# A hybrid encoder trunk on eight cores: the sample tile's projections second, its output block ahead of the last tile's, and another order at both ends

## The chip, the cores and the metric

The program runs on the 8 NeuronCores of one Trainium2 chip. Every core runs the same program on its own share of the data, and no core waits for another. The metric is the device time of the slowest core, in microseconds (us). Engines are named as in the profile: PE (TensorE, matmuls), PEld (its weight loads), DVE (VectorE), ACT (ScalarE), POOL (GpSimd), SP (SyncE, which issues nearly all transfers) and the 16 DMA engines of a core.

## The reference

One layer, then a final norm (shapes: 32,768 prompt rows and 1,024 sample rows of 1,024 numbers, over all cores):

```python
hn = rmsnorm(h, g_mix)
hA, bA, cA, zA, vB, zB = split(hn @ w_in)          # 4 x 512 and 2 x 512 columns
u = cA * hA;  c = causal width-3 convolution of u + conv_b
yA = bA * c * silu(zA)
yB = ((trailing mean of vB over 2/4/8/16 frames - vB) @ pool_w[g]) * pool_scale * silu(zB)
h = h + concat(yA, yB) @ w_out
h = h + (p @ w_ple) * sigmoid(rmsnorm(h, g_ple) @ w_ple_gate)
y = rmsnorm(h, g_final)
```

Prompt streams start from zero history; the sample streams (32 frames each) start from the cached last 2 rows of u and 15 rows of v, and both return such rows as states.

## The kernel before

**Tiles.** A core has 8 prompt tiles of 512 rows, which follow each other in time, and one sample tile of 128 rows (4 streams of 32). `NPS` is 8, `NT` 9, and `SPOS` is the sample tile's place in the order of projections: last. A tile's rows are handled in blocks of 128: 4 per prompt tile, 1 for the sample tile, 33 in all; q numbers them.

**Projection units.** Unit n (0 to 35) is channel group c = n % 4 of tile n // 4. It makes six projections of the tile's normed, transposed rows `hnT`: h and c (lines 504 and 505), z and b (line 521, in the text "A 0 to 3") and v and z of the pooling part (line 529, "B"), each of 8 matmuls. A matmul has 512 columns for a prompt tile and 128 for the sample tile. ACT and DVE make the convolution from them (`u_copy`, `u_mul`, `conv0`, `taps`, `b_mul`), POOL the product `mix_a`; the window sums run on POOL (groups 3 and 2) or DVE (1 and 0), then `pooled` (DVE), `pool_mm` (PE) and `mix_b` (DVE). `pooled(n - 1)` and `mix_b(n - 1)` run in unit n.

**Output blocks.** Block q has `wout` (16 matmuls of 512 columns, in the unit that `w_at` names), `add_out` (DVE), `cast_h` and `square2` (ACT), a transpose, and one unit later (`g_at`) `gate` (16 matmuls) and `ple` (4), `tanh` (ACT), `gate_ple` (DVE), `add_gate` (POOL), `square3` (ACT), `final` (DVE) and the store. `wout(q)` of a tile runs during the projections of the next tile, so the last tile's blocks have only the sample tile's projections beside them. The buffer `th` is written by `square2`, `tanh` and `square3` alike.

**What a unit waits for.** Each engine has its own list in program order (`tensor_program`, `scalar_program`, `vector_program`, `gpsimd_program`, `sync_program`), joined by semaphores only. PSUM has 7 banks that are taken in turn (`use_bank`), and one more (`TR`) for transposes on PE. A row block is normed (`square1`, `stat1`, `pow1`, `scale1`) a unit ahead of its transpose; the transposes `n_transposes` and `o_transposes` run on PE for the early blocks, later ones by DMA (`n_by_dma`, `o_by_dma`).

**The start.** All weights come as float32, 512 KB a load, through nine staging buffers that are later the kernel's own (`yT[1]`, `th`, `gfin`, `pin`, `xo`), and are converted to bfloat16 by ACT, DVE or POOL. SP's list is in order: a load whose buffer isn't converted yet holds up every load behind it, input rows (`load_xn`, `load_xo`) included. A halo of 16 rows ahead of a core's first prompt row is projected as well (`hA`, `hB`).

Of the kernel before, what the change touches and what calls it, by code (L numbers as in the profile page):

```python
# [18 lines left out]
def build(NPS):  # L19
    NT = NPS + 1  # L20
    SPOS = NPS
# [35 lines left out]
    with es:  # L57
# [30 lines left out]
        th = sb("th0", [128, D], F32)  # L88
        UP = [sb(f"UP{c}", [128, 1, 2 + 512], F32) for c in range(4)]
        VP = [sb(f"VP{g}", [128, 1, 16 + 512], F32) for g in range(4)]  # L90
        US = [sb(f"US{c}", [128, 4, 2 + 32], F32) for c in range(4)]
        VS = [sb(f"VS{g}", [128, 4, 16 + 32], F32) for g in range(4)]
# [46 lines left out]

        def is_s(i):  # L140
            return i == SPOS
# [15 lines left out]
        def rows_of(q):  # L157

            i = tile_of[q]
            return None if is_s(i) else prompts.index(i) * 512 + (q - q0[i]) * 128  # L160

        def prompts_before(i):
            return len([t for t in prompts if t < i])

        NU = 4 * NT
        w_at, tr_at = {}, {}
        for i in range(NT):
            for j in range(nsub(i)):  # L170
                w_at[4 * (i + 1) + j] = q0[i] + j
                if i >= 1:
                    tr_at[4 * (i - 1) + j] = q0[i] + j
        g_at = {n + 1: q for n, q in w_at.items()}
        NALL = max(g_at) + 1
        norm_at = {}
        for n, q in tr_at.items():
            norm_at.setdefault(n if n < 4 else n - 1, []).append(q)
# [76 lines left out]
        def n_by_dma(q):  # L255
            return tile_of[q] >= 3

        def o_by_dma(q):
            return q0[1] <= q < q0[LAST]

        def n_dmas(r, q):

            return len([p for p in range(q) if p % 2 == r and n_by_dma(p)])

        def o_dmas(q):
            return len([p for p in range(q) if o_by_dma(p)])

        def o_on_pe(q):
            return len([p for p in range(q) if not o_by_dma(p)])
# [8 lines left out]
        def wait_hb_free(e, q):  # L278
            if o_by_dma(q - 1):
                e.wait_ge(d_to, 16 * o_dmas(q))  # L280
            else:
                e.wait_ge(pe_to, o_on_pe(q))
# [15 lines left out]
        use_tr(("halo", 0), (v_hT, 1))  # L298
        for n in range(NALL):
            c = n % 4  # L300
            if n < NU:
                use_bank(("A", n, 0), (a_u, n + 1))
                use_bank(("A", n, 1), (v_u, n + 1))
                if n == 0:
                    use_bank(("A", n, 2), (a_z, n + 1))
                    use_bank(("A", n, 3), (v_y, n + 1))
                if n < 4:
                    use_bank(("hA", n, 0), (a_hh, c + 1))
                    use_bank(("hA", n, 1), (v_hu, c + 1))
                if n >= 4 and n in tr_at and not n_by_dma(tr_at[n]):  # L310
                    use_tr(("N", tr_at[n]), (v_nT, tr_at[n] + 1))
            if n == NU:
                use_bank(("M", n - 1), (v_m, n))
            if n in g_at:
                q = g_at[n]
                for hf in range(2):
                    use_bank(("G", q, hf), (a_th, 2 * q + hf + 1))
                for hf in range(2):
                    use_bank(("P", q, hf), (v_gp, 2 * q + hf + 1))
            if n < NU:  # L320
                if n >= 1:
                    use_bank(("M", n - 1), (v_m, n))
                    use_bank(("A", n, 2), (a_z, n + 1))
                    use_bank(("A", n, 3), (v_y, n + 1))
            if n in w_at:
                q = w_at[n]
                for hf in range(2):
                    use_bank(("W", q, hf), (v_add, 2 * q + hf + 1))
            if n < NU:
# [4 lines left out]
                if n < 4 and n in tr_at:  # L334
                    use_tr(("N", tr_at[n]), (v_nT, tr_at[n] + 1))
# [932 lines left out]
```

## Time and profile before

| | |
|---|---|
| time before, median of 3 runs (lowest to highest) | 714.56 us (713.86 to 715.6) |
| the profiled execution's own time | 715.15 us |
| its span, slowest core (core 6) | 713.5 us, mean granted clock 0.967 |
| spans of the 8 cores | 700.8 to 713.5 us |
| PE busy over the span | 640.1 us (90%) |
| DVE, ACT, POOL busy | 340.7, 349.0, 273.5 us |
| moved by DMA | 92.02 MB, mean 129 GB/s |

The span is that from a core's first to its last instruction; 1.65 us of the execution's time lie outside it. Matmul ends are modelled, so a stretch of PE is best read from start to start.

### The profile page before, as it was taken

Reading aid. Unit: us, or ns where it says so; the run is one execution under the profiler, and the core shown is the slowest. Engines: PE = TensorE matmul, PEld = TensorE weight load, DVE = VectorE, ACT = ScalarE, POOL = GpSimd, SP = SyncE. Lnnn points to the kernel's source line nnn. Section 1 sums busy time; section 2 is a strip of 40 time slices with the busy share of each in tenths; the row PEclk is TensorE's granted clock in tenths of the full one; section 3 lists DMA queues with packets and bytes.
Section 4 is the critical chain, followed back from the end, with each engine's and each line's share of the span. In section 5 each row is a group of like instructions: output and inputs, shape, how many; then the busy total and the mean of one; then the engine's idle time right before and its main releaser. Section 6 shows DMA issues by size and latency. Waiting matters only on the chain.

```text
span 713.5 us, 11030 instructions; the slowest of 8 cores (700.8 to 713.5 us)
## 1 busy us (share of the span) xinstructions
PE 640.1 (90%) x3162; PEld 299.6 (42%) x3224; DVE 340.7 (48%) x590; ACT 349.0 (49%) x582; POOL 273.5 (38%) x311
## 2 busy tenths in 40 slices
PE   2868884899999999999999999999999999979873
PEld 1324431344444444444444444444444444444531
DVE  3266624445454554454445444555455544554532
ACT  4345505354555555555555555555555444444341
POOL 2043434252254226433643354434543354234321
PEclk9979997999999999999999999999999999999997
DMA  8988355822454544444253455443423222224301
GB/s 248 325 285 265 110 171 195 243 107 90 104 147 119 119 119 130 136 110 118 71 186 99 103 111 135 119 119 114 145 78 77 83 99 72 75 77 98 63 31 60
DMA packets 80042, 92.02 MB, mean 129 GB/s; under 512 B 60000, under 2 KB 60768, under 8 KB 79984
## 3 DMA queue, kind: packets, MB, share of 16 engines
q1 hardware_dynamic: 32464, 79.51, 33.9%
q10 hardware_dynamic: 47520, 11.80, 10.8%
q8 instruction: 28, 0.46, 0.3%
q14 instruction: 30, 0.25, 0.1%
HBM read 62.02 MB, written 17.48 MB: 111 GB/s over the span
## 4 chain that ended last, share of the span: by engine, by line
PE 78%; DMA 6%; issue 5%; POOL 3%; DVE 3%; ACT 2%; SPq 2%; another core or an unknown queue 0%; DVEq 0%; POOLq 0%; ACTq 0%
PE PB L391 41%; PE PB L463 16%; PE PB L448 13%; DMA xn<-xp 4%; PE PB L477 4%; PE PB L403 1%; POOL xo L992 1%; DMA hbT<-hb 1%; POOL woutb L996 1%; PE TR L410 1%; PE PB L435 1%; DMA xo<-w_gate 1%; DVE xo L751 1%; ACT hb L560 1%; ACT th L582 0%
## 5 line engine op out<-in xcount | busy, mean ns | idle before, releaser
L391 PE MATMUL PB<-hnT,winA 128*128 128x512 bf16 (+1 forms) x1104 | 242.3, 372 | 7.7 <-DVE tB L829 5.5
L941 POOL TENSOR_TENSOR st<-st,nh 128x1 f32<-128x1 f32 x99 | 56.6, 572 | 270.3 <-DVE st L719 145.6
L391 PEld LDWEIGHTS PB<-hnT,winA 128*128 128x128 bf16 x1120 | 106.8, 100 | 125.2 <-issue 15.8
L463 PE MATMUL PB<-wgb,hbT 128*128 128x512 bf16 x514 | 122.3, 389 | 9.2 <-DVE hbT L744 6.3
L391 PE MATMUL PB<-hnT,winB 128*128 128x512 bf16 (+1 forms) x567 | 119.3, 361 | 0.6
L448 PE MATMUL PB<-woutb,yT 128*128 128x512 bf16 x511 | 117.5, 379 | 1.5 <-DVE yT L840 0.8
L992 POOL TENSOR_TENSOR xo<-xo,th 128x1024 f32<-128x1024 f32 x33 | 77.6, 2352 | 52.2 <-DVE th L758 46.9
L463 PEld LDWEIGHTS PB<-wgb,hbT 128*128 128x128 bf16 x528 | 52.1, 100 | 72.9 <-issue 15.6
L391 PEld LDWEIGHTS PB<-hnT,winB 128*128 128x128 bf16 x576 | 53.7, 98 | 60.4
L448 PEld LDWEIGHTS PB<-woutb,yT 128*128 128x128 bf16 x528 | 51.5, 98 | 62.2 <-issue 0.9
L751 DVE TENSOR_TENSOR xo<-PB,xo 128x512 f32<-128x512 f32 x66 | 45.4, 691 | 66.3 <-PE PB L448 63.2
L589 ACT ACTIVATE th<-PB,st 128x512 f32<-128x512 f32 x66 | 45.1, 686 | 54.5 <-PE PB L463 43.9
L560 ACT ACTIVATE hb<-xo 128x512 bf16<-128x512 f32 x66 | 41.2, 628 | 43.6 <-DVE xo L751 43.2
L766 DVE SCALAR_TENSOR_TENSOR xo<-xo,st,gfin_sb 128x1024 f32<-128x1024 f32 x33 | 47.1, 1428 | 26.6 <-POOL st L941 26.6
L758 DVE SCALAR_TENSOR_TENSOR th<-th,PB 128x512 f32<-128x512 f32 x66 | 42.4, 683 | 33.7 <-PE PB L477 30.5
L594 ACT ACTIVATE th<-xo 128x1024 f32<-128x1024 f32 x33 | 34.9, 1058 | 48.1 <-POOL xo L992 48.1
L613 ACT ACTIVATE tA<-UP,prm_sb 128x512 f32<-128x512 f32 x32 | 26.0, 813 | 58.8 <-DVE UP L782 58.8
L800 DVE TENSOR_TENSOR tA<-PB,tA 128x512 f32<-128x512 f32 (+1 forms) x36 | 23.2, 646 | 59.3 <-PE PB L391 59.2
L782 DVE TENSOR_TENSOR UP<-PB,UP 128x512 f32<-128x512 f32 x32 | 22.1, 692 | 56.8 <-PE PB L391 55.8
L967 POOL TENSOR_TENSOR yT<-tA 128x512 bf16<-128x512 f32 (+1 forms) x36 | 43.2, 1200 | 12.2 <-DVE tA L800 12.2
L546 ACT ACTIVATE hn<-xn 128x1024 bf16<-128x1024 f32 x29 | 30.3, 1047 | 23.7 <-DMA xn<-xp 23.7
L619 ACT ACTIVATE tA<-PB 128x512 f32<-128x512 f32 (+1 forms) x36 | 20.1, 560 | 40.8 <-PE PB L391 40.8
(95 smaller groups left out, 567.7 us busy)
## 6 DMA issues: line engine op xcount, KB each, us to landing
xn<-xp SPq DMA_DIRECT2D x32, 512.0 KB, 5.9
xo<-xp SPq DMA_DIRECT2D x32, 512.0 KB, 3.7
yp<-xo SPq DMA_DIRECT2D x32, 512.0 KB, 2.9
xo<-w_in SPq DMA_DIRECT2D x9, 512.0 KB, 6.8
pin<-ppT SPq DMA_DIRECT2D x8, 512.0 KB, 5.2
yT<-w_in SPq DMA_DIRECT2D x6, 512.0 KB, 6.8
xo<-w_gate SPq DMA_DIRECT2D x6, 512.0 KB, 6.7
th<-w_in SPq DMA_DIRECT2D x3, 512.0 KB, 9.5
```

The lines of the kernel that those rows point to most:

```text
L391: mm = e.matmul(dst[:, 0:n], lhsT=wts[:, c, k, r * 128:(r + 1) * 128], rhs=src[:, k, 0:n], start=(k == 0), stop=(k == 7))
L448: mm = e.matmul(b[:, :], lhsT=yT[i % 2][:, k, j * 128:(j + 1) * 128], rhs=woutb[:, k, hf * 512:(hf + 1) * 512], start=(k == 0), stop=(k == 7))
L463: mm = e.matmul(b[:, :], lhsT=hbT[:, k, :], rhs=wgb[:, k, hf * 512:(hf + 1) * 512], start=(k == 0), stop=(k == 7))
L560: e.activation(out=hb[:, hf * 512:(hf + 1) * 512], in_=xo[:, q % NXO, hf * 512:(hf + 1) * 512], func=AF.Copy).then_inc(a_hb, 1)
L589: e.activation(out=th[:, hf * 512:(hf + 1) * 512], in_=bank("G", q, hf)[:, :], func=AF.Tanh, scale=st2[:, q:q + 1]).then_inc(a_th, 1)
L594: e.activation(out=th[:, :], in_=xo[:, q % NXO, :], func=AF.Square, accum_out=st3[:, q:q + 1]).then_inc(a_sq3, 1)
L751: e.tensor_tensor(out=x, in0=bank("W", q, hf)[:, :], in1=x, op=ALU.add).then_inc(v_add, 1)
L758: e.scalar_tensor_tensor(out=t, in0=t, scalar=1.0, in1=bank("P", q, hf)[:, :], op0=ALU.add, op1=ALU.mult).then_inc(v_gp, 1)
L766: e.scalar_tensor_tensor(out=x, in0=x, scalar=st3[:, q:q + 1], in1=gfin[:], op0=ALU.mult, op1=ALU.mult).then_inc(v_fin, 1)
L941: e.tensor_tensor(out=col, in0=col, in1=nh[:, :], op=ALU.pow).then_inc(done, 1)
L967: e.tensor_tensor(out=yT[i % 2][:, c, 0:T], in0=tA3[:, 0:T], in1=tA2[:, 0:T], op=ALU.mult).then_inc(g_ya, 1)
L992: e.tensor_tensor(out=x, in0=x, in1=th[:, :], op=ALU.add).then_inc(g_add, 1)
```

## The change

The sample tile becomes tile 1 of the projections (units 4 to 7), with buffers of its own for rows and results (`hnTS`, `yTS`); its histories lie in the part of the gate weights' buffer that is filled last. Output blocks get a numbering of their own, r, in the order tiles 0 to 6, sample, tile 7. The projections have no output block beside them in the sample tile; blocks 0 to 27 run two tiles (in projection order) behind their own, and blocks 28 to 32 after the last projections. At the start the halo's transposes come after unit 0's A projections, the weight conversions and the early loads are dealt out in another order, the eight cache loads stand ahead of unit 1's weights, and three convert steps of the gate weights wait for the sample tile to be done. At the end `square2` writes `hn` in place of `th`, and each engine has a loop of its own.

```diff
@@ -18,7 +18,7 @@
-    SPOS = NPS
+    SPOS = 1
...
+        hnTS = sb("hnTS", [128, 8, 128], BF16)
+        yTS = sb("yTS", [128, 8, 128], BF16)
...
+        SUV = wgb[:, 5:8, :].bitcast(F32).rearrange("p k n -> p (k n)")
...
+        otiles = prompts[:-1] + [SPOS, LAST]
+        o0 = [sum(nsub(t) for t in otiles[:m]) for m in range(NT + 1)]
+        oblock = [(m, i, j) for m, i in enumerate(otiles) for j in range(nsub(i))]
...
+        for r, (m, i, j) in enumerate(oblock):
+            w_at[4 * (m + 2) + j if m < NPS - 1 else NU + r - o0[NPS - 1]] = r
+        for i in range(2, NT):
+            for j in range(4):
+                tr_at[4 * (i - 1) + j] = q0[i] + j
+        tr_at[2] = q0[SPOS]
+        g_at = {n + 1: r for n, r in w_at.items()}
...
+            return tr_unit.get(q, 0) >= 10
+
+        def o_by_dma(r):
+            return 2 <= r < o0[NPS - 1] - 1
...
                     if n == 0:
                         proj_as_landed(n)
+                        e.wait_ge(a_hhn, 1)
+                        take_tr("halo", 0)
+                        transposes(hn[0], 0, 8, HALO).then_inc(pe_th, 1)
...
+                elif n in w_at:
+                    wout(w_at[n])
                 if n in g_at:
                     gate(g_at[n])
                     ple(g_at[n])
+                if 8 <= n <= NU:
+                    pool_mm(n - 1)
+                if 1 <= n < NU:
+                    for r in (2, 3):
+                        proj(take("A", n, r), winA, c, r, src, T, pe_a)
+                if 1 <= n < 8:
+                    pool_mm(n - 1)
...
+                if n == 8:
+                    e.wait_ge(v_c2, NS_DONE)
+                    e.wait_ge(v_pl, NS_DONE)
+                    e.wait_ge(d_states, 16 * 8)
                     for k in (5, 7):
                         convert(("gate", k), wgb[:, k, :], scale=prm[:, 8 + k:9 + k])
+            for n in range(NU, NALL):
+                if n > NU:
+                    square3(g_at[n - 1])
+                if n in w_at:
+                    cast_h(w_at[n])
+                    square2_end(w_at[n])
+                tanh(g_at[n])
+            square3(g_at[NALL - 1])
...
+            for n in range(NU, NALL):
+                copy_hbT(w_at[n - 1])
+                if n == NU:
+                    stat2(w_at[n - 1])
+                    pooled(n - 1)
+                if n in w_at:
+                    add_out(w_at[n])
+                if n > NU:
+                    stat3(g_at[n - 1])
+                    final(g_at[n - 1])
+                if n in w_at:
+                    stat2(w_at[n])
+                gate_ple(g_at[n])
+                if n == NU:
+                    mix_b(n - 1)
```

The rest of the difference moves conversions: `out` weights 0 to 3 are converted on POOL in unit 3 (before, all eight), 4 to 7 on DVE in units 4 and 5; gate weights 0 and 1 in unit 7, the others in unit 8 (before, all in unit 4); `ple` weights in unit 9 (before, 5). The third quarter of each unit's A weights goes with the fourth to ACT, and for n below 8 `pooled(n - 1)` stands ahead of `u_mul(n)` on DVE.

PE's list at the end of the program, before, from the last unit of the sample tile. `wgb` are the gate weights, `woutb` those of `wout`, `wpb` those of `ple`, `pwb` those of `pool_mm`, `TR<-idb,hb` a block's transposes, and `PB<-hnT` with 128 columns projections of the sample tile:

```order
L435 MATMUL PB<-tB,pwb 128x128
L391 MATMUL PB<-hnT,winA 128x128 x16
L448 MATMUL PB<-woutb,yT 128x512 x16
L391 MATMUL PB<-hnT,winB 128x128 x16
L410 MATMUL TR<-idb,hb 128x128 x8
L435 MATMUL PB<-tB,pwb 128x128
L463 MATMUL PB<-wgb,hbT 128x512 x16
L477 MATMUL PB<-wpb,pT 128x512 x4
L448 MATMUL PB<-woutb,yT 128x512 x16
L410 MATMUL TR<-idb,hb 128x128 x8
L463 MATMUL PB<-wgb,hbT 128x512 x16
L477 MATMUL PB<-wpb,pT 128x512 x4
```

And the end of PE's list in the change, from the last unit's B projections (`yTS` holds the sample tile's results):

```order
L410 MATMUL PB<-hnT,winB 128x512 x16
L429 MATMUL TR<-idb,hb 128x128 x8
L466 MATMUL PB<-woutb,yTS 128x512 x16
L481 MATMUL PB<-wgb,hbT 128x512 x16
L494 MATMUL PB<-wpb,pT 128x512 x4
L454 MATMUL PB<-tB,pwb 128x512
L429 MATMUL TR<-idb,hb 128x128 x8
L466 MATMUL PB<-woutb,yT 128x512 x16
L481 MATMUL PB<-wgb,hbT 128x512 x16
L494 MATMUL PB<-wpb,pT 128x512 x4
L429 MATMUL TR<-idb,hb 128x128 x8
L466 MATMUL PB<-woutb,yT 128x512 x16
```

Before, projections of the sample tile stood between the output work of the last prompt tile; now the end holds none, and is `wout` of a block, gate and `ple` of the block before it, and the transposes, five times over, with the sample tile's `wout` first.

PE's list where the second tile's projections begin, before (from the `wout` of unit 4 to the end of unit 5; `TR<-idb,hn` are transposes of norm'd rows):

```order
L448 MATMUL PB<-woutb,yT 128x512 x16
L391 MATMUL PB<-hnT,winB 128x512 x16
L410 MATMUL TR<-idb,hb 128x128 x8
L391 MATMUL PB<-hnT,winA 128x512 x16
L410 MATMUL TR<-idb,hn 128x128 x8
L463 MATMUL PB<-wgb,hbT 128x512 x16
L477 MATMUL PB<-wpb,pT 128x512 x4
L435 MATMUL PB<-tB,pwb 128x512
L391 MATMUL PB<-hnT,winA 128x512 x16
L448 MATMUL PB<-woutb,yT 128x512 x16
L391 MATMUL PB<-hnT,winB 128x512 x16
```

The same place in the change, from the start of unit 7, the sample tile's last, to the end of unit 8; `hnTS` holds the sample tile's rows:

```order
L410 MATMUL PB<-hnTS,winA 128x128 x16
L429 MATMUL TR<-idb,hn 128x128 x8
L410 MATMUL PB<-hnTS,winA 128x128 x16
L454 MATMUL PB<-tB,pwb 128x128
L410 MATMUL PB<-hnTS,winB 128x128 x16
L410 MATMUL PB<-hnT,winA 128x512 x16
L429 MATMUL TR<-idb,hn 128x128 x8
L454 MATMUL PB<-tB,pwb 128x128
L410 MATMUL PB<-hnT,winA 128x512 x16
L466 MATMUL PB<-woutb,yT 128x512 x16
L410 MATMUL PB<-hnT,winB 128x512 x16
L429 MATMUL TR<-idb,hb 128x128 x8
```

The second prompt tile followed the first at once; now the sample tile's units stand between them, and in unit 8 `pool_mm` is back ahead of the second pair of A projections, behind which it stands in units 1 to 7.

SP's list around the first output rows and the gate weights, before; `xn` are rows to be norm'd, `xo` rows of the output blocks or staged weights:

```order
L1073 DMA pin<-w_out 128x1024
L1073 DMA xo<-w_out 128x1024
L1049 DMA xo<-xp 128x1024
L1073 DMA xo<-w_gate 128x1024 x3
L1073 DMA gfin_sb<-w_gate 128x1024
L1061 DMA pin<-ppT 128x1024
L1040 DMA xn<-xp 128x1024
L1073 DMA xo<-w_gate 128x1024 x3
L1073 DMA gfin_sb<-w_gate 128x1024
L1073 DMA xo<-w_ple 128x1024 x2
```

And in the change (`sconv_s`, `spool_s` are the sample tile's states, kept in `wgb`):

```order
L1141 DMA xo<-w_out 128x1024
L1106 DMA xn<-xp 128x1024
L1141 DMA xo<-w_gate 128x1024
L1116 DMA xo<-xp 128x1024
L1141 DMA xo<-w_gate 128x1024 x2
L1141 DMA gfin_sb<-w_gate 128x1024
L1106 DMA xn<-xp 128x1024
L1127 DMA pin<-ppT 128x1024
L1141 DMA xo<-w_gate 128x1024 x2
L1106 DMA xn<-xp 128x1024
L1158 DMA sconv_s<-wgb 128x4x2
L1160 DMA spool_s<-wgb 128x4x15
```

One gate load now stands ahead of the output rows (`xo<-xp`), which no longer wait for all eight conversions on POOL, and the next input rows (`xn<-xp`) ahead of the inputs `pin<-ppT`.

## Rows read from the trace of the kernel before

**Rows 1.** The page: PE's busy tenths and GB/s moved in 40 slices of 17.8 us.

```profile
PE   2868884899999999999999999999999999979873
...
GB/s 248 325 285 265 110 171 195 243 107 90 104 147 119 119 119 130 136 110 118 71 186 99 103 111 135 119 119 114 145 78 77 83 99 72 75 77 98 63 31 60
```

**Rows 2.** Windows: us, PE, PEld, DVE, ACT, POOL busy (instructions), clock, DMA share, GB/s.

```profile
0.00:21.77 21.77, 4.34 (x40) 3.40 (x41) 7.73 (x17) 10.25 (x17) 4.51 (x10) 1.00 0.87 262
21.77:89.42 67.65, 54.99 (x320) 25.92 (x324) 37.09 (x79) 34.76 (x67) 22.42 (x27) 0.90 0.74 241
89.42:184.61 95.19, 79.12 (x376) 36.66 (x385) 43.60 (x69) 40.97 (x64) 35.24 (x39) 0.91 0.46 151
184.61:625.56 440.95, 438.30 (x2003) 199.53 (x2042) 216.05 (x350) 229.98 (x370) 182.69 (x205) 1.00 0.42 113
625.56:703.26 77.70, 63.34 (x431) 34.09 (x436) 33.78 (x72) 31.84 (x66) 25.78 (x29) 0.93 0.27 68
703.26:713.50 10.24, 0.00 (x0) 0.00 (x0) 2.39 (x4) 1.15 (x2) 2.88 (x2) 0.68 0.13 51
```

**Rows 3.** Timeline of PE from 640 us: start, us, instructions, idle before and releaser.

```profile
642.47 4.95 PE L463 MATMUL PB<-wgb,hbT 128*128 128x512 bf16 x15 [1.85 <-DVE hbT L744]
...
656.49 3.61 PE L463 MATMUL PB<-wgb,hbT 128*128 128x512 bf16 x15 [0.86 <-DVE hbT L744]
...
682.97 0.22 PE L435 MATMUL PB<-tB,pwb 128*128 128x128 bf16 x1 [2.21 <-DVE tB L821]
...
697.41 4.98 PE L463 MATMUL PB<-wgb,hbT 128*128 128x512 bf16 x16 [1.82 <-DVE hbT L744]
```

**Rows 4.** The page's groups of the output blocks: busy us, mean ns of one.

```profile
L992 POOL TENSOR_TENSOR xo<-xo,th 128x1024 f32<-128x1024 f32 x33 | 77.6, 2352 | 52.2 <-DVE th L758 46.9
...
L589 ACT ACTIVATE th<-PB,st 128x512 f32<-128x512 f32 x66 | 45.1, 686 | 54.5 <-PE PB L463 43.9
L560 ACT ACTIVATE hb<-xo 128x512 bf16<-128x512 f32 x66 | 41.2, 628 | 43.6 <-DVE xo L751 43.2
...
L758 DVE SCALAR_TENSOR_TENSOR th<-th,PB 128x512 f32<-128x512 f32 x66 | 42.4, 683 | 33.7 <-PE PB L477 30.5
```

**Rows 5.** Timeline of PE, the start.

```profile
21.48 0.36 PE L410 MATMUL TR<-idb,hn 16*128 16x16 bf16 x8 [3.22 <-ACT hn L662]
...
40.05 5.97 PE L391 MATMUL PB<-hnT,winA 128*128 128x512 bf16 x16 [0.23 <-issue]
...
144.14 1.10 PE L410 MATMUL TR<-idb,hb 128*128 128x128 bf16 x8 [3.04 <-ACT hb L560]
```

**Rows 6.** Timeline of DVE and ACT, weight conversions of unit 1; POOL, a window sum.

```profile
37.71 1.89 DVE L847 TENSOR_SCALAR winA<-yT,prm_sb 128x512 bf16<-128x512 f32 x2
...
38.38 1.32 ACT L646 ACTIVATE winA<-yT,prm_sb 128x512 bf16<-128x512 f32 x2
...
44.11 1.26 POOL L980 TENSOR_TENSOR sB<-sA 128x512 f32<-128x512 f32 x1
```

**Rows 7.** Timeline of SP and ACT ahead of the first gate.

```profile
95.40 0.33 SPq L1049 DMA_DIRECT2D xo<-xp  x1
...
99.27 0.69 SPq L1040 DMA_DIRECT2D xn<-xp  x1
...
111.12 1.06 ACT L546 ACTIVATE hn<-xn 128x1024 bf16<-128x1024 f32 x1 [16.37 <-DMA xn<-xp]
...
113.31 1.15 ACT L551 ACTIVATE hn<-xn,st 128x1024 bf16<-128x1024 f32 x1 [0.56 <-POOL st L941]
```

**Rows 8.** Timeline of POOL, DVE and ACT, operations of a sample unit.

```profile
640.14 1.47 POOL L980 TENSOR_TENSOR sA<-VS 128x184 f32<-128x184 f32 x1
...
641.85 0.28 DVE L782 TENSOR_TENSOR US<-PB,US 128x128 f32<-128x128 f32 x1
...
642.22 0.49 ACT L613 ACTIVATE tA<-US,prm_sb 128x128 f32<-128x128 f32 x1 [1.52 <-DVE US L782]
```

**Rows 9.** Window with cache loads, columns as in rows 2.

```profile
126.00:129.00 3.00, 2.74 (x13) 1.40 (x15) 1.82 (x4) 0.43 (x1) 0.03 (x1) 1.00 0.44 32
```

More of the change, by code:

```diff
@@ L906, in vector_program @@
-                if n == NU:
-                    mix_b(n - 1)
+                if n == 0:
+                    e.wait_ge(pe_th, 1)
+                    e.tensor_copy(out=hnTh[:], in_=TR[:, :].rearrange(
+                        "p (k t) -> p k t", k=8)[:, :, 0:HALO]).then_inc(v_hT, 1)
+                if 1 <= n < 8:
+                    pooled(n - 1)
+                if n < 4:
+                    halo_u(n)
+                u_mul(n)
+                if n >= 8:
+                    pooled(n - 1)
@@ L908, in vector_program @@
+                if n in tr_at and not n_by_dma(tr_at[n]):
+                    copy_hnT(tr_at[n])
+                if n < 3:
+                    convert_in(("in", n + 1, 0))
+                taps(n)
                 if n in g_at:
                     gate_ple(g_at[n])
-                if 1 <= n < NU:
+                if n >= 1:
                     mix_b(n - 1)
-                for q in norm_at.get(n, []):
-                    stat1(q)
+                if n in norm_at:
+                    stat1(norm_at[n])
@@ L1130, in sync_program @@
                 e.dma_start(out=VS[c][:, :, 1:16], in_=cpoolT[:, c, :, :]).then_inc(d_cache, 16)
+            load_in(1, 0, 6)
+            load_xn(4)
+            load_in(2, 0, 6)
+            load_in(3, 0, 4)
+            load_xn(5)
+            load_in(3, 4, 6)
+            for k in range(3):
+                load_stage(("out", k))
+            load_xn(6)
+            for k in range(3, 6):
+                load_stage(("out", k))
+            load_xn(7)
+            for k in range(6, 8):
+                load_stage(("out", k))
+            load_xn(8)
+            load_stage(("gate", 0))
+            load_xo(0)
+            for k in range(1, 4):
+                load_stage(("gate", k))
+            load_xn(9)
+            load_p(0)
+            load_stage(("gate", 4))
+            load_stage(("gate", 5))
+            load_xn(10)
+            for n in range(4 * SPOS, NS_DONE):
+                states(n)
+            load_stage(("gate", 6))
+            load_stage(("gate", 7))
+            load_stage(("ple", 0))
+            load_stage(("ple", 1))
             load_xo(1)
@@ L1133, in sync_program @@
             e.dma_start(out=gfin[:], in_=gfin_in).then_inc(d_gfin, 16)
-            for n in range(4, NALL):
-                i, c = n // 4, n % 4
-                if n < NU:
-                    for q in norm_at.get(n + 1, []):
-                        load_xn(q)
-                if n >= 6 and n - 2 in w_at:
+            for n in range(8, NALL):
+                if n + 1 in norm_at:
+                    load_xn(norm_at[n + 1])
+                if n >= 10:
                     store_y(w_at[n - 2])
```

377 lines of the change are left out of this document (174 added, 203 removed).

## The prediction, on record before the changed kernel ran

> **What bounds the kernel now.** I read the page's busy tenths first: PE is at 9 in nearly every slice but those at the two ends [rows 1]. Then windows cut where the work changes [rows 2]. From 184.61 to 625.56 us, units 8 to 31, PE is busy 438.30 of 440.95 us, 18.37 us a unit; a full unit has 85 matmuls of 512 columns (A 32, B 16, `wout` 16, gate 16, `ple` 4, `pool_mm` 1), so one takes 0.216 us. There other engines cost nothing. The time without full-clock PE work lies elsewhere: 21.77 us before the first projection; 162.84 us for units 0 to 7, which hold 515 such matmuls (111.2 us), some 5.3 us of transposes and 4 us of halo, 120.5 in all, so 42.3 us are idle time or half clock; 77.70 us from the sample tile's first projection to the last `ple`, which hold 201 such matmuls (43.4 us), 10.8 us of 128-column ones and 2.2 us of transposes, so 21.3 us are lost; and 10.24 us of drain. The question is how much of 42.3 and 21.3 us the new order fills.
>
> The end [rows 3] shows why it loses: the last tile's blocks come one per sample unit, and a unit takes 14.0 us (gate at 642.47 and at 656.49) though PE has 11 us of work in it; PE waits there for a block's transposes, copied only after a chain of casts, and in the last units for the pooling sums (2.21 us) and again for the transposes (1.82), after which 16 matmuls take 4.98 us where 3.45 is the full clock's time.
>
> **The end after the change.** Take T as the end of the last prompt unit's B projections; before it is 625.56. Behind it PE has the same 201 matmuls, but none of the sample tile's, 10.8 us, which move to units 4 to 7. Six transpose groups are 2.7 us. Sum: 43.4 + 2.7 = 46.1. Waits that are left: the first of the last tile's `wout` needs `mix_b(35)`, which stands behind `gate_ple(27)` on DVE; that ends two DVE operations (0.68 each, about) after `ple(27)`, while PE has about 0.65 us of other work: 1.1 us. Each later block: PE 3.45 + 3.45 + 0.86 + 0.45 = 8.2 us. Beside it runs the chain of `th`: `add_gate` 2.35, `square3` 1.25, `cast_h` 2 x 0.63, `square2_end` 1.25, `tanh` 2 x 0.69, the second half of `gate_ple` 0.68, with handovers 8.4 us [rows 4]. So PE and the chain nearly tie, 0.2 us a block, 0.8 in all. `square2` writing `hn` takes it out of the `th` hazard, but ACT's order keeps it in the chain. The last gate waits for one copy of transposes: 0.9 us, and I add 0.4 for a slower clock. T to the last `ple`: 46.1 + 1.1 + 0.8 + 0.9 + 0.4 = 49.3 us against 77.70: **28.4 us less**. The drain is the same chain (`gate_ple`, `add_gate`, `square3`, `final`, store): 10.24.
>
> **The start after the change.** Units 8 on are as before, so what counts is when the first steady unit starts: unit 8, at 184.61, before; unit 12 after, which has the same amount of prompt work behind it plus the sample tile.
> - Unit 0: the halo's transposes no longer stand ahead of A(0); they waited 3.22 us for ACT [rows 5]. The first projection then starts when the fourth transpose copy is done, at about 19.1 us instead of 21.77: 2.7 us.
> - Unit 1 started at 40.05, when DVE (37.71 + 1.89) and ACT (38.38 + 1.32) had converted its weights [rows 6]; ACT was held up by norming a block. Now ACT converts two of the four quarters at once, with nothing ahead: 32.8 to 35.4. The eight cache loads in front push later landings by up to 2.7 us, since DMA is full until 80 us (about 325 GB/s, 1.6 us for 512 KB [rows 1]); the fourth quarter still lands before ACT wants it. The halo's scaling behind one more conversion delays SP by 0.5 us, covered by loads already queued. The price of the cache loads themselves: five of them took 3 us at a DMA share of 0.44 [rows 9], so between nothing and 5 us; I take 2.7, hidden here. Unit 1 starts at 35.5.
> - Unit 2: the four window sums of unit 0 (1.2 us each) now hold up `u_mul(1)` behind `pooled(0)`, so ACT's norm and its two conversions come at 46.6 to 52.5: unit 2 starts at 52.6, after 4.5 us idle and with 16 matmuls mostly at half clock, as those from 40.05, which took 5.97 us [rows 5]. Unit 3 follows without a wait at 66.6, and unit 4 at 78.0, which before started at 89.42 [rows 2].
> - Sample units 4 to 7. PE has 2.7 us of projections and 0.45 of transposes in each. Their length is a chain: `u_mul` 0.28, `conv0` 0.49, square 1.25, scale 1.15, `v_copy`, up to four window sums on POOL (the first 1.47, the others shorter), `pooled` [rows 7, 8], with handovers 8.0, 7.3 and 5.5 us; `pooled` ahead of `u_mul` closes it into a loop. The seventh waits for input rows: block 9's load stands behind the output rows' load, which waits for the last `out` conversion in unit 5 (92 us), and such a row of loads took 11.9 us from 99.27 to 111.12 [rows 7]. Unit 8 starts at 102.5: **24.5 us for 12.6 us of PE work**.
> - Unit 8: 48 matmuls and a `wout`, 13.8 us, plus 2 us of transposes; half clock at its start (+3.2) and a `pool_mm` that waits for the last sample unit's sums (+2.5). Its gate conversions follow each other as those of unit 4 did. ACT's three waits ahead of the last two are over by then; behind them stand the two conversions and `u_copy(9)`, and PE's gate. I get gate(0) at 128.
> - Units 9 to 11: before, cache loads ahead of the input rows made PE wait 3.04 us behind unit 5 [rows 5]; they are gone, and transposes go to DMA earlier (rows by unit 10, output blocks from the third). Unit 10 at 143.6 and two units of 18.37: unit 12 at 180.3. That is **4.3 us less** than 184.61, with the sample tile's 11 us already in it.
>
> The Trainium skill (TensorE: Matmul & The Clock Gate, HAM oscillation — how this bites in real kernels) warns of just this form, thin matmuls in bursts with waits between, each of which then starts at half clock. The trace agrees as far as it goes: after 1.82 us of idle time the gate at 697.41 took 4.98 us [rows 3]. By that rule the sum would hold a cold burst in units 2, 3, 8 and 9 and not only in two of them, 3.4 us for each 16 matmuls more: an estimate of 689 us in place of 682.
>
> **Sum.** 28.4 + 4.3 = 32.7. The profiled execution took 715.15 us (span 713.5 and 1.65 around it): 682.4. It lies 0.6 us above the median of the runs, so **682 us**. Less than 0.3% (2.1 us) is what a measurement here can't tell from no change.
>
> **Bounds of what no row prices.** Cache loads 0 to 5 us; sample units, 12.6 us (PE alone) to 56 (four at the 14.0 us they take now), my value near the low end since the output work that filled them is gone; the end's block 8.2 to 9.4 us (one handover more).
>
> **Rivals.**
> - The start gives more: input rows land early, as on the cores that end at 700.8 us, and the sample tile costs 15 us: 673. Against it: the slowest core sets the time. Chance 0.15.
> - The head goes cold: units 1, 2, 3, 8 and 9 at half clock for most of their A projections, about 3.4 us for each 16 matmuls, some 12 us more than counted: 694. The rule of the Trainium skill (TensorE: Matmul & The Clock Gate) quoted above points this way. For it: a half-clock stretch in unit 1 before [rows 5]. Against: PE runs 14 us without a gap in units 3 and 8. Chance 0.17.
> - The end doesn't do what it should: the chain of `th` is longer than PE's 8.2 us, say 12 us a block, because ACT's order puts cast and square between `square3` and `tanh`. Five blocks: +19, 701. Against: the durations add up to 8.4. Chance 0.06.
> - Slower: SP's list stalls. Gates 6 and 7 are loaded only after gates 2 and 3 are converted in unit 8, behind norming of block 10, whose rows are queued behind gates 4 and 5. Each round of load and conversion is about 7 us; from five such rounds in series (35 us) the gain is gone: 717 and up. Against: before, two rounds were enough. Chance 0.02.
> - My forecast, 676 to 689: 0.60.
>
> The range 672 to 695 leaves out the last two and some of the first. Faster by over 0.3%: 0.96; within: 0.02; slower: 0.02.
>
> **What would show it.** First projection at 19 us and not 21.8; unit 1 at 35 to 36; the first `wout` near 116 to 120; unit 12's first projection near 180; gates of the last blocks 8.2 to 8.6 us apart, with PE above 9 tenths, in place of 13 to 14; the last `ple` 49 us behind T. If the sample units take over 30 us, or `wout`s of the end are over 9 us apart, I am wrong by the amount.

## The result: 1% faster, and 25 us short of the forecast

The changed kernel took 706.62 us (median of 4 runs), the kernel before 714.21 in the same comparison: ratio 0.9907, 95% interval 0.988 to 0.9933. I had given 682 us and a range from 672 to 695. (In this kernel's comparisons runs in which one die was disturbed are left out of every ratio, though a median that is quoted may hold some.) The profiled execution took 707.29 us with a span of 705.8 on its slowest core, core 2.

The page's tenths of PE and its GB/s, of the changed kernel, against [rows 1]:

```profile
PE   1878767369999999999999999999999999999992
...
GB/s 251 204 337 317 176 177 48 61 190 253 122 114 76 164 101 110 119 150 111 108 108 141 119 119 120 150 121 120 119 120 90 90 75 84 75 105 61 61 94 86
```

The 9s now reach the last slice but one: the end is full. But slice 8 is a 3, and in slices 7 and 8, from 106 to 141 us, the transfers move 48 and 61 GB/s. Windows of the changed kernel, core 2, cut at the same events as [rows 2] (columns: window and its length; busy us and instructions of PE, of weight loads, of DVE, ACT and POOL; granted clock; DMA share; GB/s):

```profile
0.00:19.21 19.21, 4.04 (x32) 3.12 (x33) 7.16 (x16) 8.73 (x15) 3.89 (x10) 1.00 0.87 259
19.21:79.22 60.01, 51.69 (x308) 23.46 (x309) 31.46 (x68) 32.13 (x62) 20.84 (x25) 0.94 0.95 290
79.22:104.07 24.85, 14.30 (x229) 13.06 (x228) 13.87 (x38) 11.99 (x30) 7.45 (x16) 1.00 0.33 109
104.07:150.58 46.51, 23.89 (x109) 10.54 (x106) 9.87 (x21) 14.54 (x23) 9.78 (x11) 0.75 0.91 93
150.58:205.06 54.48, 54.31 (x248) 24.23 (x248) 28.66 (x47) 27.37 (x45) 19.63 (x23) 0.96 0.49 157
205.06:645.36 440.30, 440.30 (x2042) 199.61 (x2040) 216.49 (x350) 230.82 (x372) 182.45 (x205) 1.00 0.40 112
645.36:694.50 49.14, 46.54 (x250) 22.27 (x248) 26.04 (x45) 24.98 (x45) 19.10 (x17) 1.00 0.24 87
694.50:705.80 11.30, 0.00 (x0) 0.00 (x0) 3.37 (x5) 1.15 (x2) 2.89 (x2) 0.62 0.24 94
```

T to the last `ple` is 49.14 us (forecast 49.3), the full units 440.30 (440.95), the sample units 24.85 (24.5). Unit 12, forecast for 180.3, starts at 205.06. The loss lies in the fourth line: 46.51 us from unit 8's first projection to the first gate, of which PE is busy 23.89. I had given that stretch 25.5 us, 102.5 to 128.

PE there, in the changed kernel (in brackets the idle time ahead of a group and what ended it):

```profile
118.20 3.62 PE L466 MATMUL PB<-woutb,yT 128*128 128x512 bf16 x16
...
137.57 1.10 PE L429 MATMUL TR<-idb,hb 128*128 128x128 bf16 x8 [12.31 <-ACT hb L577]
...
149.09 1.01 PE L429 MATMUL TR<-idb,hn 128*128 128x128 bf16 x8 [5.78 <-DVE hbT L777]
150.58 5.58 PE L481 MATMUL PB<-wgb,hbT 128*128 128x512 bf16 x16 [0.47 <-ACT wgb L665]
```

What PE waited for came from ACT and DVE. ACT's own waits in the same stretch lead on:

```profile
132.53 1.06 ACT L563 ACTIVATE hn<-xn 128x1024 bf16<-128x1024 f32 x1 [19.72 <-DMA xn<-xp]
...
146.06 1.15 ACT L665 ACTIVATE wgb<-xo,prm_sb 128x1024 bf16<-128x1024 f32 x1 [6.11 <-DMA spool_s<-wgb]
...
149.18 1.15 ACT L665 ACTIVATE wgb<-gfin_sb,prm_sb 128x1024 bf16<-128x1024 f32 x1 [1.98 <-DMA gfin_sb<-w_gate]
```

ACT stands 19.72 us for block 10's input rows, with the cast of the output block behind it. SP had issued these rows at 112.27. What it issued after them (start, and how long the issue held SP):

```profile
112.27 0.39 SPq L1106 DMA_DIRECT2D xn<-xp  x1
112.74 0.40 SPq L1158 DMA_DIRECT2D sconv_s<-wgb  x1
113.23 1.38 SPq L1160 DMA_DIRECT2D spool_s<-wgb  x1
114.70 5.76 SPq L1158 DMA_DIRECT2D sconv_s<-wgb  x1
120.56 2.62 SPq L1160 DMA_DIRECT2D spool_s<-wgb  x1
123.26 7.32 SPq L1158 DMA_DIRECT2D sconv_s<-wgb  x1
...
135.38 0.35 SPq L1141 DMA_DIRECT2D xo<-w_gate  x1
136.98 0.35 SPq L1141 DMA_DIRECT2D gfin_sb<-w_gate  x1
```

From 112.74 to 131.77 these are the eight stores of the sample tile's states, of 4 and 30 KB. The view of the transfers, window 105 to 150 us of the changed kernel, gives the median from issue to landing:

```profile
xo<-w_gate SPq DMA_DIRECT2D x3, 512.0 KB, 13.2
...
xn<-xp SPq DMA_DIRECT2D x1, 512.0 KB, 20.1
gfin_sb<-w_gate SPq DMA_DIRECT2D x1, 512.0 KB, 12.1
spool_s<-wgb SPq DMA_DIRECT2D x4, 30.0 KB, 15.8
sconv_s<-wgb SPq DMA_DIRECT2D x4, 4.0 KB, 18.1
```

And the same stores in the kernel before, where each unit issued one pair (from 630 us on):

```profile
spool_s<-VS SPq DMA_DIRECT2D x4, 30.0 KB, 3.8
sconv_s<-US SPq DMA_DIRECT2D x3, 4.0 KB, 5.5
```

The slices are cut out of wider rows, so each store is 512 pieces of 8 or 60 bytes, 4096 pieces in all. From 130 to 135 us the trace has 2743 packets, 22 GB/s and a DMA share of 1.733: 138.6 us of packet time, 51 ns each on average. The cache loads of the kernel before, pieces of the same size in the other direction, took 10 ns each (126 to 129 us: 2067 packets at a share of 0.436 [rows 9]). So did a store of 60-byte pieces that stood alone, in the kernel before from 667.2 to 668.7 us (0.212 of 16 engines for 1.5 us is 5.1 us for 513 packets):

```profile
DMA packets 513, 0.03 MB, mean 20 GB/s; under 512 B 513, under 2 KB 513, under 8 KB 513
...
q1 hardware_dynamic: 513, 0.03, 21.2%
```

So a piece of this size that is stored alone takes no longer than one that is loaded. In the bunch too most are short: half of the small packets from 130 to 135 us took 11 ns or less, and a few very long ones make the average. The 4096-byte packets are slow in the same stretch: from 115 to 120 us 95 packets at 0.786, 0.66 us each, where 421 mostly such packets from 60 to 65 us took 0.19 us each. Small pieces of their own core can hardly be what slows them. From the issue of block 10's rows to 128.8 us core 2 moved hardly any:

```profile
DMA packets 364, 1.36 MB, mean 82 GB/s; under 512 B 32, under 2 KB 32, under 8 KB 364
```

Other cores moved theirs then: core 3, whose list was 5 us ahead, has 4162 packets under 512 B from 111 to 120 us (each core's times run from its own first instruction). Whether that slows core 2's rows, or the mere issue of its own stores does, the trace doesn't say. And the cores differ: on 1, 3, 5 and 6, which issued block 10's rows first (106.1 to 109.6 us), ACT had them 6.6 to 8.2 us later; on 0, 2, 4 and 7 (110.9 to 112.3) it took 14.5 to 20.3 us.

**Theory A:** the eight small-piece stores, issued together and by all cores at about the same time, hold up all transfers for some 20 us, those that SP issued before them too. **B:** only the order counts: block 10's rows stand behind gates 4 and 5, and gates 6 and 7 behind the stores' own waits. **C:** a slow clock after the thin matmuls.

### The profile page after: what moved, and what is told of

It reads as the page before. It is cut to its first block, busy times and chain, and to the rows that moved or that the text cites. A ratio compares the mean times of both kernels' runs of the same rounds, so it can differ in the third digit from the quotient of the medians.

```text
span 705.8 us, 11092 instructions; the slowest of 8 cores (696.6 to 705.8 us)
## 1 busy us (share of the span) xinstructions
PE 635.1 (90%) x3208; PEld 296.3 (42%) x3208; DVE 336.9 (48%) x586; ACT 351.7 (50%) x588; POOL 266.0 (38%) x307
## 4 chain that ended last, share of the span: by engine, by line
PE 78%; DMA 11%; SPq 4%; issue 2%; DVE 2%; ACT 1%; POOL 1%; POOLq 0%; ACTq 0%; DVEq 0%
PE PB L410 42%; PE PB L481 16%; PE PB L466 15%; DMA xn<-xp 5%; PE PB L494 4%; DMA yT<-w_in 3%; DMA xo<-w_ple 2%; SPq L1141 1%; SPq L1174 1%; PE PB L454 1%; POOL xo L1048 1%; ACT winA L671 1%; SPq L1173 0%; PE TR L429 0%; POOL st L997 0%
## 5 line engine op out<-in xcount | busy, mean ns | idle before, releaser
L410 PE MATMUL PB<-hnT,winA 128*128 128x512 bf16 x992 | 230.8, 387 | 7.8 <-ACT winA L671 7.8
L410 PEld LDWEIGHTS PB<-hnT,winA 128*128 128x128 bf16 x992 | 98.2, 99 | 128.8 <-issue 17.5
L466 PE MATMUL PB<-woutb,yT 128*128 128x512 bf16 x512 | 115.7, 379 | 1.2 <-DVE yT L873 1.2
L410 PE MATMUL PB<-hnT,winB 128*128 128x512 bf16 x512 | 115.7, 379 | 0.0
L466 PEld LDWEIGHTS PB<-woutb,yT 128*128 128x128 bf16 x512 | 49.9, 98 | 60.8 <-issue 1.4
L410 PEld LDWEIGHTS PB<-hnT,winB 128*128 128x128 bf16 x512 | 49.9, 98 | 59.4
L1023 POOL TENSOR_TENSOR yT<-tA 128x512 bf16<-128x512 f32 x32 | 41.1, 1284 | 25.5 <-DVE tA L833 25.3
L654 ACT ACTIVATE VP<-PB 128x512 f32<-128x512 f32 x32 | 19.0, 594 | 39.8 <-issue 36.9
```

Of the source, the lines that this page charges most:

```text
L410: mm = e.matmul(dst[:, 0:n], lhsT=wts[:, c, k, r * 128:(r + 1) * 128], rhs=src[:, k, 0:n], start=(k == 0), stop=(k == 7))
L466: mm = e.matmul(b[:, :], lhsT=yT_of(i)[:, k, j * 128:(j + 1) * 128], rhs=woutb[:, k, hf * 512:(hf + 1) * 512], start=(k == 0), stop=(k == 7))
L1023: e.tensor_tensor(out=yT_of(i)[:, c, 0:T], in0=tA3[:, 0:T], in1=tA2[:, 0:T], op=ALU.mult).then_inc(g_ya, 1)
```

## The experiments

**Without the stores.** The changed kernel, with the sample states not written and no engine waiting for them:

```
-            for n in range(4 * SPOS, NS_DONE):
-                states(n)
```

> The changed kernel without its eight stores of the sample tile's states (two outputs are not written, all else is computed). In the changed kernel these eight stand in SP's list between the input rows of block 10 and the loads of gates 6 and 7; block 10's rows took 20 us to land, and PE's first gate started at 150.58 us where I had 128. Theory A (the many small pieces of these stores, issued by all cores at once, hold up all other transfers): block 10's rows land within 5 to 8 us of their issue at 112 us, gates 6 and 7 by about 128, the first gate starts at 128 to 132, and the time is 685 to 690 us, some 18 to 21 less than the changed kernel's 706.6. Theory B (only the order of the list and the waits for buffers): the first gate at 142 to 150, 698 to 706 us. Theory C (a slow clock after the thin matmuls of the sample units): nothing moves, 704 to 707 us.

Measured: 688.95 us, ratio to the kernel before 0.9645 (0.9615 to 0.9675). The first gate is at 129.59:

```profile
129.59 3.40 PE L481 MATMUL PB<-wgb,hbT 128*128 128x512 bf16 x15
```

On all cores ACT has block 10's rows 5.4 to 8.4 us after their issue. These are theory A's numbers. C is out, and so is one half of B, since block 10's rows still stand behind gates 4 and 5. The other half, the waits for the stores themselves, went away together with the stores; the third and fourth experiments bear on it.

**Few pieces, later.** GpSimd first copies the slices into two compact buffers, which leave in two stores:

```
+    e.tensor_copy(out=scs[:, c, :, :], in_=US[c][:, :, T_:T_ + 2]).then_inc(g_st, 1)
+    e.tensor_copy(out=sps[:, gof(n), :, :], in_=VS[gof(n)][:, :, 33:48]).then_inc(g_st, 1)
...
+                if n == 12:
+                    e.wait_ge(g_st, 8)
+                    e.dma_start(out=sconv_s[:], in_=scs[:]).then_inc(d_states, 16)
+                    e.dma_start(out=spool_s[:], in_=sps[:]).then_inc(d_states, 16)
```

> The changed kernel with all outputs, but the eight state slices are first copied by GpSimd into two compact buffers and leave in two stores, 256 pieces of 128 and 960 bytes in place of 4096 of 8 and 60 bytes, issued one steady unit later (with unit 12). Theory A with the number of pieces as its cause: as without the stores, 685 to 691 us, first gate at 128 to 133. If it is any store at this place, however cut, that hurts, it can't be told here, since the place moves as well; then the two stores themselves would take over 10 us to land. Theory B: 698 to 706 us.

Measured: 687.47 us, ratio 0.9624 (0.9598 to 0.9649), with all outputs. The stores land in 3.4 and 3.5 us, and the first gate starts at 132.24:

```profile
132.24 3.62 PE L484 MATMUL PB<-wgb,hbT 128*128 128x512 bf16 x16
```

So 19 us of the changed kernel's time hang on how and where these bytes are stored.

**The same few pieces at the old place.**

```
             load_xn(10)
-            for n in range(4 * SPOS, NS_DONE):
-                states(n)
+            e.wait_ge(g_st, 8)
+            e.dma_start(out=sconv_s[:], in_=scs[:]).then_inc(d_states, 16)
+            e.dma_start(out=spool_s[:], in_=sps[:]).then_inc(d_states, 16)
             load_stage(("gate", 6))
```

> The two compact state stores (256 pieces) at the place where the changed kernel has its eight (in SP's list behind block 10's rows, ahead of gates 6 and 7). It separates the number of pieces from the place. Theory A (the pieces): block 10's rows, issued ahead of them, land in 5 to 8 us and gate 6 a few us after the stores; SP waits up to 3 us for the copies, the first gate starts at 127 to 133 us, 686 to 690 us. If a store at this place hurts whatever its pieces (SP waiting there for the last sample unit with two gate loads behind it): the first gate past 140, 697 us and more.

Measured: 687.69 us (0.9641, 0.9595 to 0.9688). Transfers from 105 to 150 us, to be read against the changed kernel's above:

```profile
xn<-xp SPq DMA_DIRECT2D x4, 512.0 KB, 8.7
xo<-w_gate SPq DMA_DIRECT2D x3, 512.0 KB, 5.5
...
gfin_sb<-w_gate SPq DMA_DIRECT2D x1, 512.0 KB, 4.8
...
spool_s<-sps SPq DMA_DIRECT2D x1, 120.0 KB, 5.5
sconv_s<-scs SPq DMA_DIRECT2D x1, 16.0 KB, 7.1
```

Block 10's rows, issued at 112.45, are with ACT at 120.15. The same bytes from the same place in the list, in 256 pieces, cost nothing that shows. The place is not the cause. One more thing is different from the changed kernel: the two stores leave from buffers of their own, so the gate conversions wait for GpSimd's copies and no longer for a landing. The changed kernel's wait for a landing was 6.11 us, behind the 19.72 for the rows; how much of the 19 us each of them holds is not parted.

**Only the order.** In the changed kernel, `load_xn(10)` moved up behind `load_xn(9)`; the eight stores stay.

> The changed kernel with one line moved: the input rows of block 10 are loaded right behind those of block 9, ahead of the sample tile's ple input and of gates 4 and 5. The state stores stay. Theory B (block 10's rows stand behind gates 4 and 5, so ACT's norm and its gate conversions are late): the first gate at 128 to 135 us and 685 to 692 us. Theory A: block 10's rows are there in time, but gates 6 and 7 still stand behind the stores and crawl with them (landed at 147 and 149 us), so the first gate stays past 145 us and the time at 700 to 707 us.

Measured: 703.67 us (0.9849, 0.9808 to 0.989). ACT's wait for the rows is gone, and these stand in its place:

```profile
140.38 1.15 ACT L665 ACTIVATE wgb<-xo,prm_sb 128x1024 bf16<-128x1024 f32 x1 [14.28 <-DMA spool_s<-wgb]
145.67 1.15 ACT L665 ACTIVATE wgb<-gfin_sb,prm_sb 128x1024 bf16<-128x1024 f32 x1 [4.14 <-DMA gfin_sb<-w_gate]
```

The conversions of gates 5 to 7 overwrite the buffer that the states are stored from (`US` and `VS` lie in `wgb`), so they wait for the stores themselves. With the rows there in time the stores still hold up the first gate, to 147.45. Reordering gives 3 us of the 19.

**A bunch in the kernel before.** Eight stores of that shape added with unit 12, back to back, of other data:

```
+                if n == 12:
+                    for c in range(4):
+                        e.dma_start(out=sconv_s[:, c, :, :], in_=icnt[:, :, 0:2]).then_inc(d_bunch, 16)
+                        e.dma_start(out=spool_s[:, c, :, :], in_=icnt[:, :, 0:15]).then_inc(d_bunch, 16)
```

> The kernel before, with eight more stores of the same shape as the sample states (512 pieces of 8 or of 60 bytes each, 4096 in all, of other data, overwritten later) issued back to back with unit 12, in the steady state, where about one block of rows and of output is moved per unit. Theory A: the stores take 12 to 25 us from issue to landing, where the pairs of before take 4 to 5, the rows and transposes issued behind them land over 10 us later than usual, and PE idles for some us in units 12 to 14, so the time is 1 to 10 us over before. If bunching alone costs nothing: they land in 4 to 6 us each and the time is that of before within 1 us.

Measured: 725.35 us, a single time and so without an interval, against a median of 713.79; that is 11.6 us more, just past the 1 to 10 of the expectation. The stores land in 14.3 and 14.5 us, and PE waits 8.23 us for a transpose that goes through DMA:

```profile
288.09 6.57 PE L464 MATMUL PB<-wgb,hbT 128*128 128x512 bf16 x16 [8.23 <-DMA hbT<-hb]
```

The next three kernels have intervals.

**By number or by bunch.** The compact version with its two buffers padded, so that the pieces stay small. First one pair with each of units 12 to 15, then all eight with unit 12, then four with unit 12 and four with unit 14:

```
+                if 12 <= n < 16:
+                    e.wait_ge(g_st, 8)
+                    e.dma_start(out=sconv_s[:, n - 12, :, :], in_=scs[:, n - 12, :, 0:2])...
+                    e.dma_start(out=spool_s[:, n - 12, :, :], in_=sps[:, n - 12, :, 0:15])...
```

> The version with compact state stores, but with the two buffers padded so that the pieces stay small (4096 of 8 and 60 bytes, as in the changed kernel), one pair of stores with each of units 12 to 15, in the steady state. It asks whether small pieces cost by their number or by coming in one bunch. If by the bunch: each pair lands in 4 to 6 us, as the pairs of the kernel before did (5.0 and 3.8 us), and the time stays at 687 to 689 us. If by the number: the same cost as for the bunch in the steady state, which in the kernel before was some 10 us: 694 us and more.

> The same small pieces as in the kernel with one pair per unit, but all eight stores back to back with unit 12. The kernel before with such a bunch added took 725 us in its one undisturbed time, 11 over its median. Theory A (a bunch of small stores from all cores clogs the transfers): the stores take 12 to 25 us to land, rows and transposes behind them are over 10 us late, PE idles in units 12 to 14, 693 to 700 us. If those 11 us were chance, and the bunch hurts only where weights are awaited: 687 to 690 us.

> The small pieces of the state stores again in the steady state, in two bunches of four stores (2048 pieces each), with units 12 and 14. One bunch of eight cost 9 us over four pairs one unit apart. If the cost grows with what is in flight at once: each bunch lands in 8 to 12 us and costs little, 687 to 691 us. If any bunch costs the same stall, two of them cost twice: 696 us or more.

Measured: spread 687.01 us (0.9638, 0.9613 to 0.9663), one bunch 696.07 (0.9768, 0.9725 to 0.9811), two bunches of four 694.21 (0.9726, 0.9673 to 0.9778). Transfers of the spread one, then of the bunch:

```profile
spool_s<-sps SPq DMA_DIRECT2D x4, 30.0 KB, 7.4
...
sconv_s<-scs SPq DMA_DIRECT2D x4, 4.0 KB, 6.1
```

```profile
spool_s<-sps SPq DMA_DIRECT2D x4, 30.0 KB, 13.3
sconv_s<-scs SPq DMA_DIRECT2D x4, 4.0 KB, 14.7
```

The spread stores land somewhat later than the 4 to 6 us that I had expected, and no PE wait shows behind them. 4096 small pieces cost nothing that can be measured in pairs one unit apart, and 9 us in one bunch, though only transposes and rows with slack are in their way there. Windows of the bunch's slowest core show the same picture as the changed kernel's head, in the steady state (columns as above: the DMA share goes to 1.98 and 1.57 at 28 and 47 GB/s):

```profile
180.00:185.00 5.00, 3.61 (x18) 1.49 (x17) 2.48 (x5) 2.52 (x5) 0.55 (x1) 1.00 1.98 28
185.00:190.00 5.00, 2.95 (x14) 1.15 (x12) 1.53 (x3) 1.64 (x3) 0.75 (x2) 1.00 1.57 47
```

Two bunches of four fell between my two cases: each stall is shorter (5.32 us for `hbT` in the second, where one bunch of eight had 7.18; landings of 9.3 and 10.8 us), but the two together cost 7 of the 9 us, and the intervals of one bunch and of two overlap.

**The cache loads.** On the version with compact stores, the eight cache loads also become two, into the same compact buffers, and GpSimd unpacks them.

> The version with compact state stores (687.5 us), and now also with the cache of the sample tile loaded in two transfers of 256 pieces into the same two buffers, unpacked by two GpSimd copies, in place of eight loads of 4096 pieces of 8 and 60 bytes. In both versions so far the stretch in which those eight loads run moved some 15 to 60 GB/s for over 4 us while the weights of unit 1 waited behind them. If what the small pieces cost there goes through to the first full unit: unit 1 starts at 34 to 36 us in place of 39, and the time is 3 to 5 us less, 682 to 684.5. If the sample units or a later wait (input rows, the conversions) take it up again: unit 1 earlier, unit 12 not, 686 to 688 us.

Measured: 687.02 us (0.9636, 0.9604 to 0.9668): no gain. PE of core 0, its slowest:

```profile
35.51 3.61 PE L414 MATMUL PB<-hnT,winA 128*128 128x512 bf16 x16 [1.72 <-DVE winA L884]
...
52.42 6.49 PE L414 MATMUL PB<-hnT,winA 128*128 128x512 bf16 x16 [4.36 <-ACT winA L675]
```

Unit 1 starts at 35.51, just where the forecast had it, and not at 38.96 as in the changed kernel or at 39.60 as in the version that it was built on; so the small loads cost 3.5 to 4.1 us there (I had taken 2.7, hidden). But unit 2 waits 4.36 us for its conversion and runs its first 16 matmuls mostly at half clock, 6.49 us where 3.61 is the full clock's, and the gain is gone: by unit 4's `pool_mm`, at 81.56 us, it is level with the version without compact loads (81.64).

**`u_mul` ahead of `pooled` in units 1 to 3**, on the version with compact loads and stores:

```
-                if 1 <= n < 8:
+                if 4 <= n < 8:
                     pooled(n - 1)
...
                 u_mul(n)
-                if n >= 8:
+                if 1 <= n < 4 or n >= 8:
                     pooled(n - 1)
```

> The version with compact cache loads and compact state stores (687.0 us), in which unit 1 started at 35.5 us, 4 us sooner than without the compact loads, though no time was gained: its unit 2 waited 4.36 us for ACT's conversion and then ran its first 16 matmuls in 6.49 us. ACT had stood 4.82 us for u_mul of unit 1, which DVE does only behind pooled of unit 0, whose window sums come from GpSimd. Here u_mul stands ahead of pooled in units 1 to 3, as in the kernel before; in units 4 to 7 it stays behind. If that wait is what gave the 4 us back: unit 2 starts at 48 to 50 us instead of 52.4 with full-clock matmuls, unit 4 at 73 to 76 instead of 78, and 683 to 685 us. If units 3 and 4 then wait for weights still being loaded (transfers are full until 80 us): 686 to 688 us.

Measured: 686.36 us (0.9635, 0.9614 to 0.9656). Unit 2 at 51.05, 1.4 us sooner and not the 2.4 to 4.4 of my expectation; the sample units' waits behind it are as before. This can't be told from no change.

**Rows of blocks 9 and 10 sooner**, on the version with compact loads and stores, without the edit just shown:

```
             load_xn(8)
+            load_xn(9)
             load_stage(("gate", 0))
...
-            load_xn(9)
+            load_xn(10)
             load_p(0)
             load_stage(("gate", 4))
             load_stage(("gate", 5))
-            load_xn(10)
```

> The same version with compact loads and stores, and the input rows of blocks 9 and 10 loaded earlier in SP's list: block 9 behind block 8, ahead of the gates and of the output rows (it landed at 105.9 to 108.3 us, when ACT had waited 3 to 5 us for it in the last sample unit), block 10 in its place. If that wait is on PE's path: the first output projection at 114 to 116 us in place of 118 to 121, 683.5 to 685.5 us. If the gate weights, now later by two rows of loads, or the chain of the sample units take it up: 686.5 to 688 us.

Measured: 681.39 us (0.956, 0.9543 to 0.9578), 5.6 less than without and more than I had expected of it. PE of its slowest core:

```profile
107.48 3.61 PE L414 MATMUL PB<-hnT,winA 128*128 128x512 bf16 x16
110.93 3.62 PE L470 MATMUL PB<-woutb,yT 128*128 128x512 bf16 x15
```

ACT no longer waits for block 9 (3.20 and 5.52 us in the two versions without), nor for block 10 (7.24 and 5.20 us); which of the two loads gives how much is not parted. The first `wout` comes at 110.93 in place of 118 to 121 on the slowest cores. The second half of unit 8's A projections takes 3.61 us here, the full clock's time, where the changed kernel took 5.83; but the next kernel, with the same order of loads, took 5.30, so the clock is no steady part of the gain.

**Both edits**, `u_mul` ahead and the rows sooner, on the version with compact loads and stores:

> Both edits of the two kernels run beside this one, u_mul first in units 1 to 3 and the rows of blocks 9 and 10 earlier, on the version with compact loads and stores. If the two gains add, the last B projection of the prompt ends 4 to 5 us earlier and the time is 681 to 684 us, near the 682 that I had given for the changed kernel; if one of them is absorbed, 684 to 686; if the transfers set the start whatever the order, 686 to 688.

Measured: **679.91 us** (0.9545, 0.9522 to 0.9567), a little below the 681 to 684 of the expectation and the fastest kernel here, 34 us under the kernel before and 27 under the changed one. Its interval overlaps that of the kernel with the rows alone. Unit 12 of its slowest core starts at 177.43, T is 617.73. PE's tenths have no dip left after the sample units:

```profile
PE   1869768999999999999999999999999999999992
```

## Why the prediction was wrong, step by step

- **The end: right in size and nearly so in its terms.** T to the last `ple` 49.14 us (49.3), blocks 8.2 us apart, the waits 1.22 (1.1) and 1.37 us (0.9). Two small terms were not there: PE has no wait in the blocks between, so the chain of `th` costs nothing (0.8 in the sum), and the last gate runs at the full clock (0.4). The two waits and PE's own work, 46.54 us for 46.1, were each a little more and made up for it. Of the changed kernel, as [rows 3]:

```profile
655.62 3.61 PE L466 MATMUL PB<-woutb,yT 128*128 128x512 bf16 x16 [1.22 <-DVE yT L873]
...
663.83 3.62 PE L466 MATMUL PB<-woutb,yT 128*128 128x512 bf16 x16
...
690.01 3.61 PE L481 MATMUL PB<-wgb,hbT 128*128 128x512 bf16 x16 [1.37 <-DVE hbT L777]
```

- **The drain:** 11.30 us, not 10.24, which I had taken over from before. In the new order `final` of the block before (1.28 us from 693.96) stands on DVE ahead of the last `gate_ple`, which starts at 695.16, 1.69 us behind the start of its `ple`; before it was 0.70.
- **Units 0 to 4:** first projection 19.21 (19.1), unit 1 at 38.96 (35.5), unit 2 at 54.72 (52.6), unit 4 at 79.22 (78.0). The cache loads were mis-sized (3.5 to 4.1 us for 2.7; I had also read the window of [rows 9] as five of them, and its 2067 packets are four), and shorter waits behind them took most of it back.
- **Sample units:** 24.85 us (24.5). Right in size, and unit by unit near the chain that I had added up. I also named the wait for block 9's rows, but took it as given; moving that load and block 10's was worth 5.6 us in a kernel without the bunch.
- **The step that failed: "Its gate conversions follow each other as those of unit 4 did ... I get gate(0) at 128."** It came at 150.58. The sum has no term for the eight stores, and gives no reason for that: their landing is one of ACT's three waits, which I called "over by then", and an effect of theirs on the loads of block 10's rows and of the gates isn't weighed at all. In the changed kernel these rows took 20.1 us to land and the stores 15.8 and 18.1. I had counted the moved transfers and not what would be in flight beside them: before, a pair had a unit of 14 us to itself; after, eight come within 20 us, on all cores at about the same time, ahead of the weights on which the first gate hangs.
- **The rivals.** "SP's list stalls", which I gave 2 in 100, had the right place (gates 6 and 7, block 10's rows) and the wrong mechanism and price: not rounds of load and conversion in series, but transfers slowed several times over. It took some 19 us of the 32.7 and did not turn the sign. The cold head was not the cause: without the stores the same thin matmuls give 687 to 689 us. That this is near the 689 of the sum with cold bursts in units 2, 3, 8 and 9 is chance: on the slowest core of the version with compact stores the first 16 matmuls of units 2, 3 and 9 took 3.61 to 3.62 us, the full clock's time, and the half-clock groups were in units 1 (6.23 us) and 8 (6.01 us).
- **The account.** The profiled execution is 24.9 us over 682.4: unit 12 24.8 late, the full units 0.65 less, the drain 1.06 more, the rest 0.3 less. Of the 24.8, the bunch is some 19 to 20 (706.6 to 687.5 by the compact stores, whose unit 12 starts at 185.15, 19.9 sooner than 205.06) and 4.9 are start work that I had put too low.

The Trainium skill (DMA: Bandwidth & Descriptors, Specifications) says that transfers of less than 512 bytes run below line rate because the DMA engine reads, modifies and writes. The trace agrees that small pieces move less in their time even alone (60 bytes in 10 ns, where 4096 took 0.19 us: 6 against 22 bytes a nanosecond). But a lone store's pieces took no longer than a load's, and the spread stores, of the same pieces, cost no time, so that rule doesn't account for the 51 ns or for the 19 us. These come only with the bunch. Which part of the path is then full, and whether the stores of some cores slow the loads of others, no run here tells; a version in which only one core, or the cores one after another, stores in a bunch was not run.

## What to carry to other kernels

When an order changes, write down for each transfer not only how long it took before but what was in flight beside it, on this core and, in a program that all cores run at about the same time, on the others; a price read from a lone transfer doesn't hold for eight back to back. Small strided pieces go into a compact buffer first (256 pieces for 4096, same bytes), or one pair at a time where nothing is awaited. And when a wait for input rows is on the chain, look at what stands ahead of their load in the issuing list: here two loads moved up in it were worth 5.6 us.

## What the hardware showed that I had not expected

- A bunch of small-piece stores slows transfers issued before it: block 10's rows, issued 0.5 us ahead of the first store, took 20.1 us, where the seven such loads from 100 to 190 us took 5.7 (median) in the kernel without the stores. Hardly any small piece of its own core was moved in that time (32 of 364 packets), while other cores moved theirs.
- The issues themselves block: SP was held 5.76 and 7.32 us by two single 4 KB stores, whose data had long been ready; the kernel before's own state stores from 629 us on held it 0.37 to 0.54. All that stands behind them in its list is late by that too.
- The stall outlasts the data: 4096 pieces are 136 KB, and slices 7 and 8 of the page, 35 us, stay under 65 GB/s (from 107 to 112 us, ahead of the stores, nothing moves).
- The DMA share, which adds up the time of every packet, goes above one: 1.73 and 1.98 in windows of the stall. The page's digits stop at 9, so the sign to look for is a share over 1 at 20 to 50 GB/s in windows.
